# Encoder layer: the projection's stores of rounded (high) parts issued from ScalarE's queue instead of the sync engine's

## The edit

`store` on the sync engine keeps the low part of each staged block; a copy of its loop, `store_top`, runs on ScalarE and issues the high part from ScalarE's queue, after the inverse root of the next block. The stores of `vc` and of `rk` stay where they were. The waits on `st_out` are unchanged.

```diff
@@ store, sync engine @@
                     sp.wait_ge(S["lo"], split_no[b])
-                    for s, buf in enumerate((st_hi[stage_at(b)], st_lo[stage_at(b)])):
+                    for s, buf in ((1, st_lo[stage_at(b)]),):
@@ scalar engine @@
+                def store_top(b):
+
+                    name, i, _ = blocks[b]
+                    if name not in STAGED or name == "vc":
+                        return
+                    act.wait_ge(S["hi"], split_no[b])
+                    for s, buf in ((0, st_hi[stage_at(b)]),):
...
+                            if name in ("qa", "qc"):
+                                at = 512 * i + 256 * hh + s * P
+                                for d in range(2):
+                                    act.dma_start(D[name][:, 64 * d:64 * d + 64, at:at + P].rearrange("t p c -> p t c"),
+                                                 src.rearrange("p (t c) -> p t c", t=T)).then_inc(st_out[stage_at(b)], 16)
...
@@ loop over the blocks, scalar engine @@
                     if kinds[b] in NORMED:
                         inverse_root(b)
+                    if n >= 2:
+                        store_top(n - 2)
                     if n >= 2 and kinds[n - 2] == "kr":
                         act.wait_ge(S["krsum"], 1)
                         nc.scalar.activation(krss[:], PB[(n - 2) % 3][:], ACT.Copy).then_inc(S["krss"], 1)
+                store_top(NB - 1)
                 for i in range(8):
                     evac(i)
```

More of the change, by code:

```diff
@@ L686, in evac @@
                                          ACT.Copy if i < 16 else ACT.Sigmoid).then_inc(S["p_out"], 1)
+                def store_top(b):
[4 more added lines that the diff above has]
+                    for s, buf in ((0, st_hi[stage_at(b)]),):
+                        if name == "qr":
+                            for hh in range(4):
+                                h = 4 * i + hh
+                                at = h * 256 + s * P
+                                act.dma_start(D["qb"][:, B_NOPE:, at:at + P].rearrange("t p c -> p t c"),
+                                             buf[32 * hh:32 * hh + 32, :].rearrange("p (t c) -> p t c", t=T)).then_inc(st_out[stage_at(b)], 16)
+                            continue
+                        for hh in range(2):
+                            src = buf[64 * hh:64 * hh + 64, :]
+                            if name in ("qa", "qc"):
[3 more added lines that the diff above has]
+                                                 src.rearrange("p (t c) -> p t c", t=T)).then_inc(st_out[stage_at(b)], 16)
+                            elif name == "qn":
+                                at = (2 * i + hh) * 256 + s * P
+                                act.dma_start(D["qb"][:, 0:B_NOPE, at:at + P].rearrange("t p c -> p t c"),
+                                             src.rearrange("p (t c) -> p t c", t=T)).then_inc(st_out[stage_at(b)], 16)
+                            elif name == "kn":
+                                act.dma_start(D["kb"][0:B_NOPE, 2 * (2 * i + hh) + s, :], src).then_inc(st_out[stage_at(b)], 16)
+                            else:
+                                act.dma_start(D[name][64 * s:64 * s + 64, 2 * i + hh, :], src).then_inc(st_out[stage_at(b)], 16)
                 def rope_hi(j):
```

## The program it belongs to

```python
h = rms_norm(x, g)
proj = h @ w_in                                   # 1024 x 6048
qa, ka, va, cq, ckv, kr, qc, kc, vc, gates = jnp.split(proj, offsets, axis=-1)
qa, ka = rms_norm(qa), rms_norm(ka)               # per head of 64; qc, kc likewise
q = rms_norm(cq) @ w_uq                           # 8 heads: 64 plain + 32 turned by position
kv = rms_norm(ckv) @ w_ukv                        # 8 heads: 64 key + 64 value
k = concat(k_nope, rope(kr)); q = concat(q_nope, rope(q_rope)); both rms_norm
oa, ob, oc = diff_attention(...), latent_attention(...), window_gqa(...)
x = x + (sigmoid(gates) * (oa @ Wa, ob @ Wb, oc @ Wc) summed) @ w_o
x = x + expert_choice_ffn(rms_norm(x))            # 16 experts, the 128 best tokens each
```

## Baseline

| what | value |
|---|---|
| median of 3 runs | 2062.23 us (2059.32 to 2062.64) |
| profiled execution, its own time | 2061.18 us |
| its span | 2059.4 us |
| mean granted TensorE clock | 0.973 |
| PE busy | 1935.5 us (94%) |
| DVE busy | 1323.4 us (64%) |
| ACT busy | 1111.1 us (54%) |
| DMA queue q1 | 206224 packets, 374.98 MB, 51.7% |

### Profiler output for the unedited kernel

One profiled execution on the slowest core, in us unless ns is written; L12 is line 12 of the kernel. 1 busy time (PEld: TensorE's weight loads), 2 busy tenths in 40 slices (PEclk: granted clock), 3 DMA queues, 4 the chain that ended last, 5 costly groups with the idle time before them and its releaser, 6 DMA issues. The chain is left out here.

```text
span 2059.4 us, 31693 instructions
## 1 busy us (share of the span) xinstructions
PE 1935.5 (94%) x10106; PEld 1637.6 (80%) x10106; DVE 1323.4 (64%) x1962; ACT 1111.1 (54%) x1634; POOL 266.9 (13%) x317
## 2 busy tenths in 40 slices
PE   7999999999999999999989899997199999999997
PEld 7877777888887888899988788876188888888885
DVE  4356554121001998787867534477889999999994
ACT  4455554221111888677766511110288888888884
POOL 3400002000000345200005000000111111212110
PEclk9999999999999999999999999998599999999998
DMA  5136568343522542111138333331699999999992
GB/s 164 38 105 177 154 188 250 126 138 120 220 81 66 150 137 77 59 37 34 42 118 258 123 113 125 123 109 57 260 341 397 397 392 401 396 397 395 396 397 81
DMA packets 211049, 393.22 MB, mean 191 GB/s; under 512 B 34680, under 2 KB 112760, under 8 KB 210304
## 3 DMA queue, kind: packets, MB, share of 16 engines
q1 hardware_dynamic: 206224, 374.98, 51.7%
q0 software_dynamic: 4752, 17.30, 3.3%
HBM read 317.21 MB, written 75.01 MB: 190 GB/s over the span
## 5 line engine op out<-in xcount | busy, mean ns | idle before, releaser
L2679 DVE TENSOR_TENSOR e_lo<-raw,e_hi 128x1024 fp32r<-128x1024 f32 x384 | 463.1, 1267 | 35.2 <-ACT e_hi L2633 33.6
L2633 ACT ACTIVATE e_hi<-raw 128x1024 fp32r<-128x1024 f32 x384 | 389.1, 1066 | 46.5 <-PE Gps L2571 17.3
L800 DVE TENSOR_TENSOR WL<-w_raw,WH 128x1024 fp32r<-128x1024 f32 (+1 forms) x52 | 60.2, 1161 | 215.5 <-ACT WH L586 215.5
L1053 PE MATMUL PB<-WH,hT_hi 128*128 128x512 f32 x448 | 174.3, 389 | 0.0
L1054 PE MATMUL PB<-WL,hT_hi 128*128 128x512 f32 x448 | 174.3, 389 | 0.0
L1055 PE MATMUL PB<-WH,hT_lo 128*128 128x512 f32 x448 | 174.3, 389 | 0.0
L685 ACT ACTIVATE p_out<-PB 128x512 f32<-128x512 f32 x64 | 38.3, 598 | 248.3 <-PE PB L1055 229.6
L979 PE MATMUL PB<-hT_hi,WH 128*128 128x512 f32 (+1 forms) x368 | 117.8, 380 | 2.0 <-DVE tv L854 2.0
L981 PE MATMUL PB<-hT_lo,WH 128*128 128x512 f32 (+1 forms) x368 | 113.2, 368 | 0.0
L983 PE MATMUL PB<-hT_hi,WL 128*128 128x512 f32 (+1 forms) x368 | 112.4, 366 | 0.0
L1541 PE MATMUL PS<-kb,q 96*128 96x512 f32 x384 | 105.4, 410 | 0.0
(11 more groups left out here) (354 smaller groups left out, 4454.6 us busy)
## 6 DMA issues: line engine op xcount, KB each, us to landing
raw<-in_w_exp_gate SPq DMA_DIRECT2D x128, 512.0 KB, 5.4
raw<-in_w_exp_up SPq DMA_DIRECT2D x128, 512.0 KB, 6.6
raw<-in_w_exp_down SPq DMA_DIRECT2D x128, 512.0 KB, 5.9
w_raw<-in_w_in SPq DMA_DIRECT2D x47, 512.0 KB, 4.5
s_sig<-p_out SPq DMA_DIRECT2D x48, 256.0 KB, 2.0
msig<-s_sig SPq DMA_DIRECT2D x48, 256.0 KB, 2.8
q<-s_qa SPq DMA_DIRECT2D x32, 256.0 KB, 4.2
q<-s_qc SPq DMA_DIRECT2D x32, 256.0 KB, 4.4
```

What stands on the lines that cost most here:

```text
L1053: nc.tensor.matmul(bank, top, WH[:, w, cols], start=(k == 0), stop=False)
L2633: nc.scalar.activation(e_hi[s % SPLIT][:], raw[(KT + SLOTS * j + s) % RAW][:], ACT.Copy).then_inc(S["w_hi"], 1)
L2679: nc.vector.tensor_tensor(e_lo[s % SPLIT][:], raw[at][:], e_hi[s % SPLIT][:].bitcast(F32), ALU.subtract)\
```

## Expected

Between 120 and 345 us TensorE was taken as nearly the limit. +1 us each for ka2 and ka3, +2 us for qn3 and +1 us for the clock made +5 us on 2062: 2067 us, range 2057 to 2078 us.

## Measured

| | before | changed |
|---|---|---|
| median of 4 runs | 2062.43 us | 2082.73 us |
| lowest, highest | 2059.32, 2064.87 us | 2080.20, 2085.08 us |
| profiled execution, its own time | 2061.18 us | 2085.08 us |
| its span | 2059.4 us | 2083.3 us |
| mean granted clock | 0.973 | 0.967 |

A forecast was written before the change was run, and what follows sets the result against it.

The forecast's parts named there:

- both mechanisms: ScalarE spends the issue time itself; high parts go out later, so their buffers come free later, 2.3 us for ka3.
- issuing is not short: Two high-part stores of a ka block took 1.12 us, two of a qn block up to 3.93 us.
- +1 us each for ka2 and ka3 after what ScalarE's idle time absorbs: Stores of ka3 land near 256.6 us, its buffer was taken at 254.30 us; ka2 likewise; +1 us each.
- For qc0 and qn2 the two orders come out about even: Buffers of qc0 and qn2: no loss counted, since the low part then goes out first.
- The worst place: At 319.61 us, stores of qn3 come right before the square on which TensorE soon waits; +2 us.
- +1 us for a clock that stays low longer: TensorE's granted clock stays low longer; +1 us in the sum.
- A second queue makes no room for the bytes: From 290 to 300 and 320 to 330 us DMA is already busy 0.92 and 0.93; no gain there.
- The way to be faster: Buffers freed earlier, as at 283.48 us: 4.4 us clock and 1.8 us idle gone, about 2056 us; chance 0.22.

## Afterwards

### Why the prediction was wrong

The direction and both mechanisms were right, the size was not: 5 us were forecast, in a range of 2057 to 2078 us, and 20.3 us were measured. The main cause is ScalarE's own time on issuing DMAs, spent ahead of work that TensorE waits for. With all stores left on the sync engine and ScalarE merely given copies of about that length (50 us in all, against 56 us of issues) at the same places, the kernel was 0.57% (11 us) slower than before. The order that comes with the change, low parts first and high parts only behind the next block's root, is the second cause: alone it cost 0.29%. Both together without the second queue cost 0.67% (12.8 us), and the projection's end came 13.6 us late, against 14.6 us in the changed kernel. So these two explain the projection, and about two thirds of the 20.3 us.

- **The sum left out the longest issues.** The prediction saw that issuing is not short, but priced only the two issues of a ka and of a qn block, and counted no loss for the qa blocks. Four issues of qa0 kept ScalarE for 6.19 us; its copy of kr came 6.1 us late, TensorE stopped for 3.52 us before the swap that reads it, and had a mean clock of 0.83 in that window. By the next square the kernel was 6.1 us behind, 5.4 of them from here. This term alone is larger than the whole forecast. With the high part of this one block issued behind the copy of kr, and all else as in the change, the stop and the 5.4 us were gone at that place. The kernel took 2076.2 us instead of 2082.7, but its projection kept only 1.4 of the 5.4 us, as the clock then fell behind a later stop; most of the rest came from later stages, for a reason that is open.
- **"+1 us each for ka2 and ka3 after what ScalarE's idle time absorbs."** The mechanism was right: the wait for the buffer went from 1.80 to 3.57 us at the second one. The absorption was not. The delay grew by 2.0 us and by 1.8 us, no less than the wait did.
- **"For qc0 and qn2 the two orders come out about even."** Wrong by 3.0 us for qc0. The high part was issued from 286.66 to 290.96 us, after the root, and ScalarE waited 8.08 us for it where it had waited 6.23. TensorE's stop behind it grew from 1.62 to 3.54 us. For the buffer of qn2 the wait fell, from 4.26 to 3.22 us.
- **"The worst place" was one block off.** The two issues of qn3 ahead of the square of qc3 were to cost 2 us. TensorE's wait there was 1.54 us, and 1.81 before: nothing lost. The loss came one block earlier, where the four issues of qc1 (3.48 us) stand ahead of the square of qc2: TensorE waited 3.29 us, where it had waited nothing, and the kernel fell 2.5 us further behind.
- **"+1 us for a clock that stays low longer"** was too small. Adding up (1 - mean clock) x length over windows of 10 us gives 5.1 us before and 8.5 us changed up to the last copy of the gate tiles, and 50.9 and 59.2 us behind it. As an estimate from these windows, which TensorE spent in part idle, the lower clock stands for up to 11.7 of the 23.9 us between the two profiled executions, 8.3 of them in stages that the prediction counted at nothing.
- **"A second queue makes no room for the bytes"** was right. The four high and four low stores of qa0 were issued within 7.38 us by one engine before (3.33 and 4.01 us, one after the other) and within 7.12 us by two after it, 6.19 us of ScalarE beside 4.46 us of the sync engine. The Trainium skill ("DMA: Bandwidth & Descriptors", section "Issuing engines are not separate DMA queues") says that DMAs started by different engines run on the same 16 DMA engines and that concurrent issue saves only the time on the sequencer, usually small beside the DMA. The trace agrees that no bandwidth is won: the median store of a high part took 4.6 us to land for qa and 6.0 us for qc, where it had taken 4.0 us. One issue was indeed the smaller part, with a median of 0.74 us for qa and 1.07 us for qc; but a block has four in a row, 3.23 to 6.19 us, and it is this sum that stands ahead of ScalarE's next instruction.
- **The way to be faster** was that parallel queues free the buffers earlier. Issued as in the change they did not: the buffer of qc0 was taken again 15.3 us after its high part was written, against 13.1 us before. With the high parts issued ahead of the next block's root it was 11.6 us, and ScalarE's waits for stores fell to 8.6 us, from 14.1 before. The kernel was still 0.72% slower.

The rest of the loss is not explained: 9.3 of the 23.9 us between the two profiled executions, about a third of it by the medians. From the last copy of the gate tiles to the end the span has 1396.8 us before. It was 1396.6, 1396.8 and 1396.7 us in the three experiments whose stores were all on the sync engine, 1395.9 us with only two stores on ScalarE's queue, and 1399.3, 1401.1 and 1406.1 us in the three kernels that issue all high parts from ScalarE (the changed one last). The code there is the same, and the time lies mostly in the attention stages. In the changed kernel the granted clock fell at a stop of the windowed attention (2.77 us) that leaves it at 1.00 in the kernel before (2.41 us). These two windows cover that stop, in the changed kernel and then before:

```profile
1146.00:1156.00 10.00, 7.23 (x35) 7.00 (x35) 3.37 (x14) 3.48 (x8) 0.00 (x0) 0.66 0.88 313
```

```profile
1130.00:1140.00 10.00, 7.49 (x61) 7.00 (x59) 5.34 (x23) 5.43 (x14) 0.00 (x0) 1.00 0.94 328
```

The engine had been busy 7.23 and 7.49 of 10 us; the clock was 0.66 and 1.00. Some of this is chance that no change of code is needed for: 26 later runs of the kernel before spread from 2059.6 to 2070.1 us, and their mean clock went down with the time, from 0.975 to 0.969. But it is not one unlucky profile: all four runs of the changed kernel had mean clocks of 0.967 to 0.969. Whether the stores on ScalarE's queue cause this, or only the moment at which the later stages begin, stays open.

### What to carry to other kernels

A DMA issue is work of the engine that issues it. On an engine that also computes, read what stands right behind each issue in its program and who waits for that; an engine that is busy half of the time has no half to give at that place. Price each kind of store by its own row (here four issues of a qa block against two of a ka block) before summing. Where an issue must go there, put it behind the instruction that others wait for: one block's store moved behind one copy took away a stop that had put the kernel 5.4 us back. Then look again at the end of the stage, which here kept only 1.4 us of this.

A second queue did not shorten the burst here (7.12 us against 7.38 for the eight issues of qa0): each issuer was held longer in it, 6.19 and 4.46 us against 3.33 and 4.01, and the stores took longer to land.

### What the runs showed of the hardware

- The length of an issue depends on the access and on what else is in flight. Two issues of ka, in rows of 4 KB, took ScalarE 1.10 to 1.15 us. Four issues of a qa or qc block, the same 256 KB each but in pieces of 512 bytes, took 3.23 to 6.19 us; the three longest (6.19, 5.89 and 5.53 us) ran while the sync engine was issuing low parts. ScalarE's next instruction starts only when the last issue ends (131.05 us, against 124.76 + 6.19 = 130.95). The Trainium skill ("Perfetto Trace Analysis", section "DMA Instruction — HWDGE (DVE, Sync)") has the sequencer free for its next instruction only when the descriptors have been generated; the trace agrees, on ScalarE.
- A stop of TensorE is followed by a lower clock at some times and not at others. Ahead of the swap for kr, stops of 3.52 us (changed kernel) and 2.34 us (high parts issued ahead of the root) were followed by a window with a mean granted clock of 0.83. The same stop of 1.99 us was followed by 0.83 in the kernel with the copies alone and by 1.00 in the one with the copies and the late order:

```profile
130.00:140.00 10.00, 10.00 (x35) 7.23 (x34) 5.59 (x7) 4.92 (x9) 0.00 (x0) 0.83 0.96 268
```

```profile
130.00:140.00 10.00, 9.91 (x40) 7.55 (x41) 5.59 (x7) 6.59 (x13) 0.00 (x0) 1.00 0.95 266
```

- Stores of the same shape took a median of 4.0 to 4.2 us to land when one engine issued all of them, and 4.6 to 6.1 us when two engines issued them side by side.
